# Requesting every weight tile of a two-block fp32 model as two half-tile transfers on one queue

## The chip, the cores and the metric

The kernel runs on one core of a Trainium2 chip. The metric is the time of one execution on the device in microseconds (us), and the median of three executions before the change is 2851.42 us. Times inside an execution come from a hardware profile of one such execution.

## What is computed

The reference runs two stacks of two layers each on 256 tokens of width 1024, all in float32. The first stack ("block 1") mixes Fourier, pooling and attention branches and ends each layer in an expert-choice feed-forward with 16 experts:

```python
def expert_choice_ffn(h, w_router, w_gate, w_up, w_down):
    B, n, D = h.shape
    cap = EC_CAPACITY_FACTOR * n // N_EXPERTS
    logits = jnp.einsum('bnd,de->bne', h, w_router).astype(jnp.float32)
    aff = jax.nn.softmax(logits, axis=-1)
    g, idx = lax.top_k(aff.transpose(0, 2, 1), cap)
    xs = jax.vmap(lambda hb, ib: hb[ib])(h, idx)
    a = jnp.einsum('becd,edf->becf', xs, w_gate)
    u = jnp.einsum('becd,edf->becf', xs, w_up)
    y = jnp.einsum('becf,efd->becd', jax.nn.silu(a) * u, w_down)
...
```

Every expert takes only 32 tokens of each stream, so its three 1024x1024 weight matrices (12 MiB) are read for very little arithmetic. The second stack ("block 2") is dense: a SwiGLU feed-forward, a mixer (an RWKV-like recurrence beside an mLSTM-like branch) and a second SwiGLU feed-forward in each layer, over all 256 tokens.

## The kernel before

All weights lie in DRAM as *tiles*, laid out by the host: 128 rows of 4096 float32 (16 KiB a row, 2 MiB a tile), or of 2048 for the second matrices of block 2's feed-forwards (8 KiB a row, 1 MiB). `build_tiles` (from L2961) lists the 346 tiles in the order in which TensorE uses them: in each layer of block 1 there are 17 tiles for the conditioning, the projections and the output, and then 96 for the experts, four of gate/up and two of down for each; in each layer of block 2 there are 60.

A tile has a place in SBUF to land in: one of six slots of `weight_ring`, or one of a few other places in `constants` and `main` that are free for a time. `place_tiles` (L216) gives each tile, ahead of time, the first place that comes free, and `due` records after which used tile it may be requested. On SyncE (SP) `refill` (L252) waits on the semaphore `used`, which TensorE raises after the last matmul of each tile, and `follow` then calls `issue` for the tiles that are due. So SP asks for a tile as soon as its place is free, several tiles ahead of TensorE, and all of these requests go down SP's one DMA queue. Before the first matmul of a tile TensorE calls `arrived` (L259), which waits on the landing semaphore of that place:

```python
pe.wait_ge(self.landed[self.home[n]].h, 16 * self.turn[n])
```

A transfer adds 16 to it when all of it has landed, and `turn` counts the tiles that the place has had. Each place has a landing semaphore of its own. The last expert tile of each layer is in `split`: it is already requested in two halves with two semaphores (L242 and L244), and TensorE waits for the second half only in the middle of that tile.

`moe_stage` (L1140) is the stage of the experts. TensorE runs 16 matmuls on each gate/up tile (L1190) and 16 on each down tile (L1215), turns the hidden values in between (L1199), and gathers and scatters tokens (L898, L1269). ScalarE and VectorE read its results. Small loads that are not tiles go through `Core.load` (L208), most on SP's queue, some on ScalarE's (ACT).

Of the kernel before, what the change touches and what calls it, by code (L numbers as in the profile page):

```python
# [72 lines left out]
class Core:  # L73
# [164 lines left out]
    def issue(self, sp, n):  # L238

        width, s = self.tiles[n]  # L240
        first = width // 2 if n in self.split else width
        sp.dma_start(self.slot(n)[:, 0:first], s[:, 0:first]).then_inc(self.landed[self.home[n]].h, 16)  # L242
        if first < width:
            sp.dma_start(self.slot(n)[:, first:width], s[:, first:width]).then_inc(self.rest.h, 16)  # L244
            self.rest.count += 16
# [11 lines left out]
                self.follow(sp, n)  # L257

    def arrived(self, pe, n):  # L259
        pe.wait_ge(self.landed[self.home[n]].h, 16 * self.turn[n])  # L260


def bc(ap, axis, n):
# [2892 lines left out]
```

## Time and profile before

| | |
|---|---|
| Median of three runs | 2851.42 us (2847.11 to 2853.93) |
| The profiled execution, its own time | 2847.25 us |
| Its span from first to last instruction | 2845.4 us |
| TensorE busy with matmuls | 2654.6 us, 93% |
| VectorE, ScalarE busy | 39%, 18% |
| Moved by DMA | 691.88 MB, 243 GB/s over the span |

The page cuts the span into 40 slices of 71 us and gives the busy share of each engine, and of the 16 DMA engines, in tenths. The chain of work that ended last is followed back from the last instruction, step by step, to whatever released it. In the lists of waits "<- DMA" means that the landing of a transfer ended the wait. "SPq" is SP's sequencer, which issues the requests: the duration of such a row is the time in which SP issued, not the time of the transfer. "To landing" is the time from the start of the issue to the last of the 16 completions. The DMA share of a stretch is the sum of its packets' durations over 16 engines' time.

### The profile page before, as it was taken

To read this page: it belongs to the slowest core of one execution; us is meant where nothing else is said; L and a number is where in the kernel's file an instruction comes from. 1 tells how busy PE (TensorE), PEld (TensorE's weight loads), DVE (VectorE), ACT (ScalarE), POOL (GpSimd) and SP (SyncE) were. 2 spreads that over 40 slices of the span, in tenths; PEclk is the share of its full clock that TensorE was granted. 3 is DMA by queue.
4 is the path that set the end of the run, shared out by engine and by line. 5 is a ranking of instruction groups with operands and counts; after the bars stand their busy time and mean duration, and the time that the engine had idled before them with its cause. 6 is when DMAs were issued, how large, how long until landed. Compare 5 with 4: busy or idle time off the path is not lost.

```text
span 2845.4 us, 36991 instructions
## 1 busy us (share of the span) xinstructions
PE 2654.6 (93%) x16182; PEld 1719.7 (60%) x16182; DVE 1096.4 (39%) x1932; ACT 513.2 (18%) x1100; POOL 0.2 (0%) x4
## 2 busy tenths in 40 slices
PE   7998999888898998878999999999999999999998
PEld 3764433333576332222685788888668668788884
DVE  2242112111323111101655547655565553664655
ACT  2042111110213110100220312112112122120220
POOL 0000000000000000000000000000000000000000
PEclk9999999999999999999999999999999999999999
DMA  9243899999965999999734533143363363304421
GB/s 366 112 181 152 356 429 427 427 428 428 404 248 231 407 427 427 427 427 427 316 119 170 210 119 120 52 153 124 132 237 133 126 240 119 118 33 148 155 97 74
DMA packets 59408, 691.88 MB, mean 243 GB/s; under 512 B 10384, under 2 KB 13072, under 8 KB 14448
## 3 DMA queue, kind: packets, MB, share of 16 engines
q1 hardware_dynamic: 55408, 685.59, 59.6%
q10 hardware_dynamic: 3840, 3.93, 0.4%
q8 instruction: 128, 2.10, 0.3%
q14 instruction: 32, 0.26, 0.0%
HBM read 688.45 MB, written 1.05 MB: 242 GB/s over the span
## 4 chain that ended last, share of the span: by engine, by line
PE 76%; DMA 19%; DVE 3%; ACT 1%; issue 1%; SPq 0%; DVEq 0%; ACTq 0%
PE banks L1551 17%; PE banks L1949 9%; PE banks L1623 9%; DMA weight_ring<-in_down 9%; DMA weight_ring<-in_gate_up 9%; PE banks L1190 7%; PE banks L1215 3%; PE banks L442 3%; PE banks L991 3%; PE banks L2454 2%; PE banks L2313 2%; PE banks L444 2%; PE banks L1541 2%; PE banks L383 1%; PE banks L898 1%; PE banks L2629 1%
## 5 line engine op out<-in xcount | busy, mean ns | idle before, releaser
L1190 PE MATMUL banks<-weight_ring,main 128*64 128x512 f32 (+1 forms) x1440 | 323.7, 595 | 28.2 <-DMA weight_ring<-in_gate_up 27.6
L1949 PE MATMUL banks<-main,weight_ring 128*128 128x256 f32 x1248 | 274.9, 380 | 0.0
L1949 PEld LDWEIGHTS banks<-main,weight_ring 128*128 128x128 f32 x1248 | 236.3, 190 | 35.9 <-issue 4.5
L1322 DVE TENSOR_TENSOR main<-banks,main 64x512 f32<-64x512 f32 (+1 forms) x64 | 44.3, 692 | 479.7 <-ACT main L1286 479.7
L1190 PEld LDWEIGHTS banks<-weight_ring,main 128*64 128x64 f32 (+1 forms) x1440 | 90.5, 124 | 229.0 <-issue 181.9
L1215 PE MATMUL banks<-weight_ring,main 128*64 128x512 f32 (+1 forms) x704 | 160.7, 600 | 37.7 <-DMA weight_ring<-in_down 37.2
L1710 DVE TENSOR_TENSOR main<-weight_ring 128x1024 f32<-128x1024 f32 (+1 forms) x168 | 158.3, 942 | 67.1 <-PE banks L1623 64.2
L1623 PE MATMUL banks<-weight_ring,main 128*128 128x512 f32 x352 | 158.9, 592 | 0.0
L1551 PE MATMUL banks<-main,constants 128*128 128x256 f32 x640 | 151.4, 380 | 0.3
L1551 PE MATMUL banks<-weight_ring,main 128*128 128x256 f32 x640 | 151.3, 379 | 0.1
L1551 PE MATMUL banks<-weight_ring,constants 128*128 128x256 f32 x640 | 151.2, 379 | 0.0
L1215 PEld LDWEIGHTS banks<-weight_ring,main 128*64 128x64 f32 (+1 forms) x704 | 45.0, 124 | 150.8 <-issue 102.3
L1551 PEld LDWEIGHTS banks<-weight_ring,main 128*128 128x128 f32 x640 | 121.4, 190 | 17.3 <-issue 0.9
L1551 PEld LDWEIGHTS banks<-weight_ring,constants 128*128 128x128 f32 x640 | 121.6, 190 | 16.5
L1327 DVE COPY main<-banks 32x512 f32<-32x512 f32 x48 | 33.1, 690 | 247.3 <-PE banks L1215 246.8
L1551 PEld LDWEIGHTS banks<-main,constants 128*128 128x128 f32 x640 | 118.3, 190 | 16.2 <-DVE main L1710 1.1
L1623 PE MATMUL banks<-main 128*128 128x512 f32 x264 | 119.8, 592 | 0.0
L1663 ACT ACTIVATE constants<-banks 128x256 f32<-128x256 f32 x160 | 61.3, 383 | 296.7 <-PE banks L1551 296.7
L1623 PEld LDWEIGHTS banks<-weight_ring,main 128*128 128x128 f32 x352 | 66.3, 190 | 78.7 <-issue 78.4
L1190 PE MATMUL banks<-main 128*32 128x512 f32 (+1 forms) x384 | 86.9, 595 | 8.2 <-DMA main<-in_gate_up 6.7
L2172 DVE TENSOR_TENSOR main<-banks,tmp 128x256 f32<-128x256 f32 x86 | 35.8, 422 | 133.6 <-PE banks L1949 132.8
L1623 PEld LDWEIGHTS banks<-main 128*128 128x128 f32 x264 | 49.8, 190 | 61.2 <-issue 59.3
(441 smaller groups left out, 3430.6 us busy)
## 6 DMA issues: line engine op xcount, KB each, us to landing
weight_ring<-in_gate_up SPq DMA_DIRECT2D x90, 2048.0 KB, 34.6
weight_ring<-in_f_in SPq DMA_DIRECT2D x44, 2048.0 KB, 7.7
weight_ring<-in_down SPq DMA_DIRECT2D x43, 2048.0 KB, 35.3
main<-in_gate_up SPq DMA_DIRECT2D x24, 2048.0 KB, 33.1
weight_ring<-in_mix_in SPq DMA_DIRECT2D x24, 2048.0 KB, 7.8
weight_ring<-in_ada_w SPq DMA_DIRECT2D x22, 2048.0 KB, 16.3
weight_ring<-in_f_out SPq DMA_DIRECT2D x44, 1024.0 KB, 4.8
constants<-in_gate_up SPq DMA_DIRECT2D x14, 2048.0 KB, 32.1
```

What stands on the lines that cost most here:

```text
L442: return pe.matmul(K.PS[:, c % BANKS, 0:m_], w[:, k, col * P:(col + 1) * P], H[:, k, 0:m_], start=k == 0, stop=k == KC - 1)
L444: return pe.matmul(K.PS[:, c % BANKS, 0:cols], H[:, k, tile * P:(tile + 1) * P], w[:, k, col:col + cols], start=k == 0, stop=k == KC - 1)
L991: m = pe.matmul(K.PS[:, c % 4, 0:n], w[:, k, (c % 4) * P:(c % 4 + 1) * P], mix[:, k, 0:n], start=k == 0, stop=k == KC - 1)
L1190: m = pe.matmul(K.PS[64 * j:64 * j + S * CAP, hf, :], x, w[:, k, j, :], start=kh + k == 0, stop=4 * kh + k == KC - 1, tile_position=(0, 64 ...
L1215: m = pe.matmul(K.PS[64 * j:64 * j + S * CAP, 3 + j, :], hT[:, k, 0:S * CAP], w[:, k % 4, j, :], start=k == 0, stop=k == KC - 1, tile_posi ...
L1541: m = pe.matmul(K.PS[:, 4 + c, g * SEQ:(g + 1) * SEQ], w[:, k, c, g, :], H[:, k, :], start=g + k == 0, stop=g == 1 and k == KC - 1, skip_g ...
L1551: m = pe.matmul(out, a[:, k, t], b[:, k, :], start=begin and k == 0, stop=end and k == 3, skip_group_check=True)
L1623: return pe.matmul(K.PS[:, BANK[i], :], a, b, start=u == 0, stop=u == STEPS - 1, skip_group_check=True)
L1663: K.mark(a_.activation(out, src, ACT.Copy), K.copied)
L1710: K.mark(v.tensor_tensor(out, a, b, ALU.subtract), K.mingled)
L1949: m = pe.matmul(K.PS[:, bank(p), 0:SEQ], wt[:, k, (p % 4) * P:(p % 4 + 1) * P], H[:, k, :], start=k == 0, stop=k == KC - 1)
L2313: m = pe.matmul(K.PS[:, 4 * t + j, 0:SEQ], w[:, k, j * P:(j + 1) * P], mix[:, k, :], start=k == 0, stop=k == KC - 1)
```

## The change

`issue` requests the tile in two column halves with two `dma_start`, one directly behind the other on SP's queue, both on the landing semaphore of the place; `arrived` waits for 32 a tile, so for both halves. In a tile of `split` it is the first half that is cut in two; its second half is requested as before. Nothing else differs.

```diff
         width, s = self.tiles[n]
         first = width // 2 if n in self.split else width
-        sp.dma_start(self.slot(n)[:, 0:first], s[:, 0:first]).then_inc(self.landed[self.home[n]].h, 16)
+        for part in (slice(0, first // 2), slice(first // 2, first)):
+            sp.dma_start(self.slot(n)[:, part], s[:, part]).then_inc(self.landed[self.home[n]].h, 16)
         if first < width:
             sp.dma_start(self.slot(n)[:, first:width], s[:, first:width]).then_inc(self.rest.h, 16)
             self.rest.count += 16
...
     def arrived(self, pe, n):
-        pe.wait_ge(self.landed[self.home[n]].h, 16 * self.turn[n])
+        pe.wait_ge(self.landed[self.home[n]].h, 32 * self.turn[n])
```

The order of the requests on SP at the end of the first layer's experts, before (the numbers behind a name are partitions x elements):

```order
L242 DMA weight_ring<-in_gate_up 128x4096 x4
L242 DMA constants<-in_down 128x4096
L242 DMA weight_ring<-in_down 128x4096
L242 DMA main<-in_down 128x4096
L242 DMA weight_ring<-in_down 128x2048
L244 DMA weight_ring<-in_down 128x2048
L242 DMA weight_ring<-in_ada_w 128x4096 x2
```

The same place in the changed kernel, whose lines are one further down:

```order
L243 DMA weight_ring<-in_gate_up 128x2048 x8
L243 DMA constants<-in_down 128x2048 x2
L243 DMA weight_ring<-in_down 128x2048 x2
L243 DMA main<-in_down 128x2048 x2
L243 DMA weight_ring<-in_down 128x1024 x2
L245 DMA weight_ring<-in_down 128x2048
L243 DMA weight_ring<-in_ada_w 128x2048 x4
```

The order of the tiles is the same, each place is asked for after the same `used`, and every request of 4096 columns has become two of 2048.

## Rows read from the trace of the kernel before

**Rows 1.** The page: TensorE's busy time, DMA by slice, the chain by engine.

```profile
PE 2654.6 (93%) x16182; PEld 1719.7 (60%) x16182; DVE 1096.4 (39%) x1932; ACT 513.2 (18%) x1100; POOL 0.2 (0%) x4
...
DMA  9243899999965999999734533143363363304421
...
PE 76%; DMA 19%; DVE 3%; ACT 1%; issue 1%; SPq 0%; DVEq 0%; ACTq 0%
```

**Rows 2.** Windows: both expert stretches, block 2, and 40 us with full queue.

```profile
core 0: us, PE busy (x) PEld busy (x) DVE busy (x) ACT busy (x) POOL busy (x), PEclk, DMA share, GB/s
...
372.00:721.30 349.30, 309.66 (x1512) 121.29 (x1508) 56.89 (x99) 49.46 (x97) 0.00 (x0) 1.00 1.01 428
...
972.00:1352.60 380.60, 324.07 (x1548) 98.15 (x1545) 41.36 (x72) 35.34 (x71) 0.00 (x0) 1.00 1.01 428
...
1395.00:2845.40 1450.40, 1421.23 (x9061) 1123.87 (x9059) 812.26 (x1295) 275.42 (x548) 0.00 (x0) 1.00 0.37 134
1131.00:1171.00 40.00, 32.48 (x160) 9.92 (x158) 3.87 (x6) 4.80 (x10) 0.00 (x0) 1.00 1.01 427
```

**Rows 3.** TensorE's waits, 372 to 721.4 us: the longest (total, times, longest).

```profile
PE banks L1215 <- DMA weight_ring<-in_down: 17.6, 15, 1.3
```

**Rows 4.** TensorE's waits, 972 to 1352.7 us: the longest.

```profile
PE banks L1215 <- DMA weight_ring<-in_down: 19.5, 14, 4.1
```

**Rows 5.** TensorE in order of time, first layer's last down tiles (start, us).

```profile
721.33 3.65 PE L1215 MATMUL banks<-weight_ring,main 128*64 128x512 f32 x16 [1.20 <-DMA weight_ring<-in_down]
...
728.24 3.65 PE L1215 MATMUL banks<-main 128*64 128x512 f32 x16 [0.69 <-ACT main L1280]
```

**Rows 6.** The same at the second layer's end.

```profile
1352.57 3.63 PE L1215 MATMUL banks<-weight_ring,main 128*32 128x512 f32 x16 [1.18 <-DMA weight_ring<-in_down]
...
1358.34 3.63 PE L1215 MATMUL banks<-weight_ring,main 128*32 128x512 f32 x16 [0.47 <-ACT main L1280]
```

**Rows 7.** DMA packets and SP's queue, 6 to 8 us: 1 KiB rows.

```profile
DMA packets 720, 0.73 MB, mean 364 GB/s; under 512 B 10, under 2 KB 720, under 8 KB 720
...
q1 hardware_dynamic: 720, 0.73, 102.7%
```

**Rows 8.** DMA packets and SP's queue, 600 to 700 us: 16 KiB rows.

```profile
DMA packets 2936, 42.75 MB, mean 427 GB/s; under 512 B 327, under 2 KB 327, under 8 KB 327
...
q1 hardware_dynamic: 2933, 42.70, 100.4%
```

**Rows 9.** First layer's split tile: its two issues, each with us to landing.

```profile
695.60 0.33 SPq L242 DMA_DIRECT2D weight_ring<-in_down  x1
weight_ring<-in_down SPq DMA_DIRECT2D x1, 1024.0 KB, 33.0
695.97 0.43 SPq L244 DMA_DIRECT2D weight_ring<-in_down  x1
weight_ring<-in_down SPq DMA_DIRECT2D x1, 1024.0 KB, 35.1
```

**Rows 10.** Second layer's split tile, in the same way.

```profile
1322.08 0.33 SPq L242 DMA_DIRECT2D main<-in_down  x1
main<-in_down SPq DMA_DIRECT2D x1, 1024.0 KB, 37.9
1322.45 0.74 SPq L244 DMA_DIRECT2D main<-in_down  x1
main<-in_down SPq DMA_DIRECT2D x1, 1024.0 KB, 40.0
```

**Rows 11.** SP in order of time: issues that took long.

```profile
1133.98 4.23 SPq L242 DMA_DIRECT2D weight_ring<-in_down  x1
...
2308.82 12.49 SPq L208 DMA_DIRECT2D constants<-in_vres_up  x1
```

**Rows 12.** The page's DMA issues of block 2's feed-forwards (KB, us to landing).

```profile
weight_ring<-in_f_in SPq DMA_DIRECT2D x44, 2048.0 KB, 7.7
...
weight_ring<-in_f_out SPq DMA_DIRECT2D x44, 1024.0 KB, 4.8
```

## The prediction

> **What bounds the kernel now.** I read the page first. TensorE is busy 93% of the span, but the chain that ended last is only 76% TensorE and 19% DMA, and the slices show where: the DMA line stands at 9 in two long runs, and well below that in the second half [rows 1]. The page's average therefore says nothing of this change; a stretch has to be looked at by itself. The windows give it. From 372 to 721.3 us and from 972 to 1352.6 us, the expert stages of block 1's two layers, the 16 DMA engines have a share of 1.01 and move 428 GB/s, without a gap. TensorE is busy 310 of 349 us and 324 of 381 us there. From 1395 us to the end (block 2) it is the other way round: TensorE 1421 of 1450 us, DMA 0.37 [rows 2].
>
> Next, who waits for whom. In both expert stretches the longest waits of TensorE are ended by the landing of a tile [rows 3, 4]. A tile costs TensorE 3.65 us for its 16 matmuls [rows 5]; it costs the DMA engines 2,097,152 bytes at 428 GB/s, so 4.90 us [rows 2]. The queue is always ahead in requests and always behind in bytes. In such a stretch the end moves by the full amount by which each tile's transfer gets longer, whatever TensorE does. In block 2 no wait of TensorE is ended by a tile; there a transfer may get longer at no price.
>
> How many tiles count? 349.3 us at 428 GB/s are 71.3 tiles and 380.6 us are 77.7, together 149. I end both stretches at the last down tile for which TensorE waits (721.33 and 1352.57 us). The next one is used only after a wait for ScalarE [rows 5, 6]: the few tiles behind it have spare time, and I count nothing for them. Before 372 us and between the stretches the queue has gaps, which take up a slightly longer transfer.
>
> **The change part by part.**
>
> *Rows of half the length.* A tile is 128 rows, eight for each of 16 engines. In 600 to 700 us there are 2,606 large packets and 327 small ones, 8 to 1: an engine moves each row as one packet, and one small packet closes its part of the request [rows 8]. After the change a tile is sixteen packets of 8 KiB and two small ones: nine more packets per engine and tile, for the same bytes. What does a packet cost beyond its bytes? Two rows with full engines give a straight line. From 6 to 8 us, 102.7% of 16 x 2 us are 32.86 us for 710 packets of 1 KiB: 46.3 ns each [rows 7]. From 600 to 700 us, 100.4% of 1,600 us are 1,606 us; less some 3 us for the small ones, that is 615.4 ns for a packet of 16 KiB [rows 8]. The slope is 569.1 ns over 15,360 bytes, 0.03705 ns a byte; 1 KiB takes 37.9 ns of it, and 8.4 ns are left as the price of a packet. Nine of them are 76 ns, 1.5% of a tile. Over 149 tiles: **11.3 us**.
>
> *A check at the right size.* The split tile already comes as two requests of 8 KiB rows in a full queue. Its halves land at 728.60 and 731.07 us in the first layer, at 1359.98 and 1362.45 in the second [rows 9, 10]: 2.47 us apart both times, 4.94 for a tile against 4.90. A landing is given to 0.1 us, so this can't tell 0 from 0.08, but it bounds the cost: below by nothing (a gain has no cause, as the bytes are the same and TensorE waits for both halves), above, if both gaps were read 0.1 too short, by 5.14 - 4.90 = 0.24 us a tile, 36 us in all. I take the 76 ns, which rest on some 3,300 packets and lie inside.
>
> *346 more requests on SP.* An issue takes SP 0.33 us, the one right behind another 0.43 [rows 9]. SP only waits for used places and issues, so 0.8 us a tile against 4.98 us of transfer cost nothing while the queue is full. If that cover were gone, the second half would be 0.4 us late; but behind the first half 2.47 us of data are still moving.
>
> *A fuller queue.* With many requests outstanding, SP was held inside an issue for 4.23 us in the second layer, and for 12.49 us in block 2 [rows 11]. Twice the requests will hold it most of the time in the expert stretches. I cost that at nothing: from 1131 to 1171 us, where several issues in a row took about 4 us, the engines kept a share of 1.01 at 427 GB/s [rows 2], because an SP that is held has a full queue below it. What is queued behind the held issue is the next tile alone, and places come free in that same order. If the queue ran dry instead, TensorE's waits would grow beyond what the pace explains.
>
> *TensorE's wait.* One wait on one semaphore as before, for a larger number: nothing. *Block 2 and the first 300 us:* their tiles get 0.08 us longer where nobody waits: nothing.
>
> **A rule against the change.** The rows show that two half-tile requests behind one another in a full queue land 2.47 us apart, which is the pace of the bytes [rows 9, 10]. The Trainium skill (DMA: Bandwidth & Descriptors, "Anatomy of one DMA — SWDGE (gpsimd) path") gives each DMA, there one issued by GpSimd, a fixed cost of about 2.0 us besides its bytes, mostly completion. Paid in series for 149 more DMAs, that would be an estimate of 298 us by that page. The trace disagrees with it for queued requests: a serial fixed cost would have put the halves over 4 us apart.
>
> **The sum.** 2847.25 us of the profiled execution + 11.3 = 2858.6 us. That execution lies 4.2 us below the median of the runs, which is what will be compared: 2851.42 + 11.3 = **2862.7 us**, 0.40% slower. A measurement of this kernel can tell about 0.2%, 5.7 us, from no change.
>
> **Rivals.**
> 1. *The packet's price is hidden* (not slower: 2851 us). The shares above 1.00 [rows 2, 7, 8] mean that an engine's packets overlap a little: it starts one before the last has ended. If all 8.4 ns lie in that overlap and the path of the bytes sets the 428 GB/s, the halves cost nothing. It decides if the overlap per packet (0.4% of 615 ns, 2.5 ns) reaches the 8.4 ns. For it: 2.47 us is nearer to half of 4.90 than to half of 4.98, within the reading. Against it: with 1 KiB packets the engines are as full and move only 364 GB/s [rows 7], so at that size the price is not hidden. The Trainium skill (the same page, "Specifications") asks only for 512 B or more for line rate; by that rule 8 KiB rows would be free. The rows of 1 KiB disagree with it. Chance 0.15.
> 2. *A request costs more than its packets* (2875 us and more). If an engine pauses between requests, 149 more pauses stand in the path; at 0.24 us each, the upper bound, 2887 us; at 0.14 (a reading 0.05 short at each half), 2872 us. Were requests fully serial, a request to an empty queue, 4.8 us for 1 MiB [rows 12], would be 9.6 for a tile in place of 7.7, about +1.9 us, or 283 us over 149 tiles: 3134 us. That the stretches hold a share of 1.01 across 8 requests in 40 us speaks against any pause now. Chance 0.05, of which 0.01 for the serial end.
> 3. *A shorter fill* (2849 us). Into an empty queue 1 MiB lands after 4.8 us, and the second half 2.47 later makes 7.3, against 7.7 for a whole tile [rows 12]. This would help a tile that is requested late and waited for. In the two stretches the queue is never empty, and elsewhere nobody waits, so at most a few such tiles of 0.4 us count. Chance 0.03.
>
> That the change does nothing (packets cut to the same size anyway) is ruled out by 327 small packets to 2,606 large ones: each large packet is a whole row.
>
> **The numbers.** Chance of the forecast 0.77; its own range 2857 to 2868 us, by 5 us of scatter between runs. Range: down to 2853, which takes in part of rival 1's spread, up to 2872, the middle of rival 2; outside lie about 0.13 below and 0.04 above. Slower by over 0.2%: the forecast less the part that scatter brings under 5.7 us (0.05), plus rival 2: 0.77. Same: rival 1 with that part and most of rival 3: 0.19. Faster: 0.04.
>
> **What would show it.** The profile afterwards should have about 44,000 more packets on SP's queue (346 tiles x 16 engines x 8, with 5,500 small ones besides). In both expert stretches: DMA share still 1.00 to 1.01, but about 422 GB/s; many issues of several us on SP, and so fewer tiles between issue and landing, which then takes well under 35 us [rows 9]. The expert stages end 5.4 and then 11.3 us later, and block 2 lasts as long as before. Wrong: 428 GB/s in the stretches (rival 1), a share below 0.99 there (rival 2, or SP too late), or a wait of TensorE for a tile in block 2.

## The result, and the profile after

The changed kernel takes 2861.77 us (median of 9 runs, 2856.24 to 2869.0) against 2850.89 us (9 runs, 2846.04 to 2856.1) on the same chip: a ratio of 1.004, 95% interval 1.0028 to 1.0052. That is 10.9 us slower (8 to 15 us by the interval); 11.3 were forecast, and the forecast time was 2862.7 us.

The page of the changed kernel, DMA by slice and the packets of SP's queue:

```profile
DMA  9243899999955999999734523034363363303422
...
q1 hardware_dynamic: 105232, 685.61, 60.1%
```

The two runs of 9s stand where they stood in [rows 1]. The queue moves the same bytes in 105,232 packets; before, the page counted

```profile
q1 hardware_dynamic: 55408, 685.59, 59.6%
```

so 49,824 have been added, eight data packets and one small one per engine for 346 tiles.

Windows of the changed kernel, both expert stretches and the same 40 us behind the start of the second (columns as in [rows 2]):

```profile
377.00:726.70 349.70, 306.62 (x1496) 120.02 (x1492) 56.19 (x98) 48.88 (x96) 0.00 (x0) 1.00 1.01 421
...
977.00:1363.00 386.00, 323.16 (x1549) 98.04 (x1549) 41.36 (x72) 36.84 (x75) 0.00 (x0) 1.00 1.01 421
...
1136.00:1176.00 40.00, 32.13 (x162) 10.01 (x160) 3.18 (x5) 4.61 (x10) 0.00 (x0) 1.00 1.01 421
```

The share is still 1.01, so the engines are as busy as in [rows 2], but they move 421 GB/s in place of 428. A tile of 2,097,152 bytes takes 4.98 us and not 4.90. The packets say the same. This is SP's queue from 600 to 700 us, the stretch of [rows 8]:

```profile
DMA packets 5777, 42.11 MB, mean 421 GB/s; under 512 B 640, under 2 KB 640, under 8 KB 640
...
q1 hardware_dynamic: 5773, 42.05, 101.1%
```

Eight large packets to one small one as before, at half the length. 101.1% of 1,600 us, less some 5 us for 640 small packets, over 5,133 large ones are 314 ns each; twice that is 628 ns against 615 before.

How much of this reached the end? TensorE's timeline at both ends of the changed kernel, against [rows 5, 6]:

```profile
728.47 3.65 PE L1216 MATMUL banks<-weight_ring,main 128*64 128x512 f32 x16 [1.22 <-DMA weight_ring<-in_down]
...
735.37 3.65 PE L1216 MATMUL banks<-main 128*64 128x512 f32 x16 [0.69 <-ACT main L1281]
...
1366.33 3.63 PE L1216 MATMUL banks<-weight_ring,main 128*32 128x512 f32 x16 [1.27 <-DMA weight_ring<-in_down]
...
1372.10 3.63 PE L1216 MATMUL banks<-weight_ring,main 128*32 128x512 f32 x16 [0.47 <-ACT main L1281]
```

The last wait for a tile ends 7.14 us later in the first layer and 13.76 us later in the second; the wait behind it is for ScalarE again. Part of this was there before the stretches began. SP's requests for the tile at the start of each stretch, first of the kernel before, then of the changed one:

```profile
352.70 0.33 SPq L242 DMA_DIRECT2D main<-in_gate_up  x1
...
961.04 0.33 SPq L242 DMA_DIRECT2D main<-in_gate_up  x1
```

```profile
354.22 0.80 SPq L243 DMA_DIRECT2D main<-in_gate_up  x2
...
968.43 0.80 SPq L243 DMA_DIRECT2D main<-in_gate_up  x2
```

They lie 1.52 and 7.39 us later, as do the requests at 296 and 934 us, ahead of the last gap in the queue. The stretches themselves have grown by 7.14 - 1.52 = 5.6 and 13.76 - 7.39 = 6.4 us, 12.0 in all, against 5.4 + 5.9 forecast.

The forecast counts tiles from 372 and 972 us on. In the kernel before, the queue was without a gap earlier than that:

```profile
328.00:372.00 44.00, 44.00 (x228) 17.30 (x226) 6.91 (x10) 8.31 (x17) 0.00 (x0) 1.00 1.00 428
940.00:972.00 32.00, 32.00 (x170) 11.69 (x168) 3.86 (x6) 7.60 (x15) 0.00 (x0) 1.00 1.00 424
```

TensorE still had landed tiles to work on there, but in a queue that never pauses a longer transfer delays every transfer behind it, and so the tiles that are waited for later. From 328 to 721.3 us and from 940 to 1352.6 us at 428 GB/s it is 80 and 84 tiles, 164 in place of 149, and at 76 ns each 12.5 us, against 12.0 measured.

The profiled execution after the change took 2869.0 us, the slowest of the nine, and its span is 21.8 us longer than that of before. Most of what the stretches don't explain is TensorE's granted clock. Windows of the changed kernel at three places, then of the kernel before at the first two of them:

```profile
1387.00:1399.00 12.00, 11.79 (x41) 9.96 (x42) 6.42 (x13) 2.22 (x5) 0.00 (x0) 0.75 1.01 418
1652.00:1660.00 8.00, 8.00 (x21) 5.41 (x20) 0.00 (x0) 0.38 (x1) 0.00 (x0) 0.57 0.02 6
2379.00:2387.00 8.00, 8.00 (x21) 5.39 (x20) 0.00 (x0) 0.41 (x1) 0.00 (x0) 0.57 0.01 4
```

```profile
1373.30:1382.20 8.90, 8.75 (x41) 7.75 (x42) 6.36 (x12) 2.15 (x4) 0.00 (x0) 1.00 1.00 423
1635.60:1642.60 7.00, 7.00 (x32) 5.67 (x32) 1.58 (x3) 0.13 (x1) 0.00 (x0) 1.00 0.01 2
```

The same 41 matmuls took 11.79 us at a granted clock of 0.75 and 8.75 us at 1.00: at the second place 21 matmuls took 8 us where 32 had taken 7. That is some 3 us a place, 9 or 10 in all. The 0.75 is a mean of two levels: 0.50 (1.2 GHz) from 1387 to 1391 us and 1.00 (2.4 GHz) again from 1395 us. Ahead of the first place TensorE had been idle for 3.36 us, ahead of the second it was busy without a pause, and in both cases the kernel before did the same and kept its clock; what made it fall in one profile and not in the other is open. A kernel with whole tiles in all but two places a layer shows such a fall too (the last experiment below, where block 2 begins; its clock is 0.51 there):

```profile
1371.00:1378.00 7.00, 6.18 (x15) 5.02 (x16) 6.89 (x15) 2.83 (x7) 0.00 (x0) 0.51 1.01 426
```

So two profiles alone would have given twice the true loss. The medians and the pace within a stretch are what can be compared.

### The profile page after: what moved, and what is told of

The parts are those of the page before. It is cut to its first block, busy times and chain, and to the rows that moved or that the text cites. A ratio compares the mean times of both kernels' runs of the same rounds, so it can differ in the third digit from the quotient of the medians.

```text
span 2867.2 us, 37337 instructions
## 1 busy us (share of the span) xinstructions
PE 2663.6 (93%) x16182; PEld 1727.2 (60%) x16182; DVE 1096.5 (38%) x1932; ACT 513.0 (18%) x1100; POOL 0.2 (0%) x4
## 3 DMA queue, kind: packets, MB, share of 16 engines
q1 hardware_dynamic: 105232, 685.61, 60.1%
HBM read 688.45 MB, written 1.05 MB: 240 GB/s over the span
## 4 chain that ended last, share of the span: by engine, by line
PE 74%; DMA 12%; SPq 9%; DVE 3%; ACT 1%; issue 1%; DVEq 0%; ACTq 0%
PE banks L1552 17%; PE banks L1950 10%; DMA weight_ring<-in_down 9%; PE banks L1624 9%; SPq L243 9%; PE banks L1191 6%; PE banks L1216 3%; PE banks L443 3%; PE banks L992 3%; PE banks L2455 2%; PE banks L2314 2%; DMA weight_ring<-in_gate_up 2%; PE banks L445 2%; PE banks L1542 2%; PE banks L899 1%; PE banks L384 1%
## 6 DMA issues: line engine op xcount, KB each, us to landing
weight_ring<-in_gate_up SPq DMA_DIRECT2D x180, 1024.0 KB, 26.4
```

## The experiments

The theory: a packet costs 8.4 ns besides its bytes, and this counts for the 149 tiles in a full queue that TensorE waits for. Rivals: the request costs, not its packets; the loss comes once, from a queue so full that SP is held; it lies outside the expert stretches. All but the last kernel replace the one `dma_start` by a loop over rectangles of the tile, and `arrived` waits for 16 times the requests that the place has had:

```diff
-        sp.dma_start(self.slot(n)[:, 0:first], s[:, 0:first]).then_inc(self.landed[self.home[n]].h, 16)
+        for rows, cols in self.cuts(n):
+            sp.dma_start(self.slot(n)[rows, cols], s[rows, cols]).then_inc(self.landed[self.home[n]].h, 16)
```

**Which tiles: only the experts', or only the others.**

```diff
+        parts = 2 if n < DEPTH * TILES1 and n % TILES1 >= ROUTED else 1
+        return [(slice(0, P), slice(width * i // parts, width * (i + 1) // parts)) for i in range(parts)]
```

> Only the 192 expert tiles of block 1 are cut into column halves, all other tiles are requested whole as before. Theory (the price lies in the two expert stretches alone): the whole loss of the change, ratio 1.004. Rival (part of it lies at the start or in block 2, by requests or clock): less, down to 1.000.

Measured: 2861.21 us, ratio 1.0034 (1.0024 to 1.0044). Its two stretches run at 421 GB/s:

```profile
377.00:727.00 350.00, 306.01 (x1490) 119.56 (x1486) 56.19 (x98) 48.87 (x96) 0.00 (x0) 1.00 1.01 421
980.00:1357.00 377.00, 316.01 (x1508) 95.74 (x1508) 41.35 (x72) 35.35 (x71) 0.00 (x0) 1.00 1.01 421
```

The counterpart has `1` and `2` exchanged.

> The counterpart: the 154 tiles that are not experts' are cut into column halves, the expert tiles are whole. Theory: nobody waits for these, ratio 1.000 (1 us at most, from the first tiles of each layer). Rival (the loss lies outside the expert stretches): up to 1.004.

Measured: 2854.42 us, ratio 1.0008 (0.9998 to 1.0018). Both together: the loss lies with the expert tiles. The other 154 tiles, cut the same way, cost some 2 us by the ratio, which the interval does not tell from nothing.

**How many packets: quarters and eighths of the columns.**

```diff
+        return [(slice(0, P), slice(width * i // 4, width * (i + 1) // 4)) for i in range(4)]
```

> Every tile as four column quarters (rows of 4 KiB, f_out tiles 2 KiB). Theory (8.4 ns a packet): 27 more packets per engine and tile, 227 ns, over 149 tiles 34 us, ratio 1.012, 5.13 us a tile or 409 GB/s in the expert stretches, block 2 unchanged. Rival (a fixed loss that comes once, from the fuller queue that holds SyncE): about the same loss as with halves, ratio 1.004. Rival (the 11 us of the change come from TensorE's clock or chance): ratio 1.000, 428 GB/s.

Measured: 2889.09 us, ratio 1.0129 (1.0114 to 1.0145). The queue from 600 to 700 us:

```profile
DMA packets 11225, 40.92 MB, mean 409 GB/s; under 512 B 1246, under 2 KB 1246, under 8 KB 11222
...
q1 hardware_dynamic: 11222, 40.87, 102.5%
```

409 GB/s, as computed. A loss that comes once would not have tripled; chance is out as well.

> Every tile as eight column parts (rows of 2 KiB). Theory: 63 more packets per engine and tile, 529 ns, 149 tiles 79 us, ratio 1.028; 5.43 us a tile, 386 GB/s in the expert stretches, DMA share above 1.00 there, although the queue now holds little more than one tile and SyncE is held most of the time. Rival (a queue of about ten requests, 7 us of work, runs dry at times): DMA share below 0.99 in the stretches and a ratio well above 1.03.

Measured: 2937.51 us, ratio 1.0304 (1.0282 to 1.0325). Its two stretches:

```profile
400.00:760.00 360.00, 288.39 (x1377) 111.22 (x1375) 53.42 (x94) 44.43 (x87) 0.00 (x0) 0.99 1.05 386
1000.00:1420.00 420.00, 329.30 (x1556) 99.56 (x1552) 41.44 (x73) 36.46 (x74) 0.00 (x0) 0.99 1.05 387
```

386 GB/s as computed, at a share of 1.05: the engines are never without work. The time is some 8 us longer than forecast (87 against 79). The pace is right, so more than 149 tiles must have counted, and the 164 of the stretches without a gap give it: at 529 ns each they make 87 us. The last tile that TensorE waits for in the second layer is 86.2 us later than before (1352.57 us, [rows 6]), so nearly all of the loss lies ahead of it:

```profile
1438.81 3.63 PE L1221 MATMUL banks<-weight_ring,main 128*32 128x512 f32 x16 [1.69 <-DMA weight_ring<-in_down]
```

The same count makes 37 us for the quarters, where the ratio gives 37.

A cut of the columns does more than shorten the packets: behind half a row the source skips 8 KiB, so a tile is no longer read as one contiguous piece. No run tests this by itself, but the traces speak against it as the cause. Packet by packet, block 2's whole rows of 8 KiB, which lie directly behind one another in DRAM, most often took 309 ns in the kernel before (4,612 of 5,632 packets). The halves of the changed kernel, which don't, most often took 309 ns as well (600 to 700 us), and whole rows of 16 KiB 611 ns before: two halves cost more than one whole either way.

**Request or packet: two requests of whole rows.** Rows keep their 16 KiB and a tile still has two requests. First the upper and the lower 64 partitions:

```diff
+        return [(slice(P * i // 2, P * (i + 1) // 2), slice(0, width)) for i in range(2)]
```

> Every tile is requested as two transfers of 64 whole rows each in place of two column halves: twice the requests, but rows of 16 KiB, so only one more packet per engine and tile (the small closing one). Theory (a packet costs 8.4 ns besides its bytes): 149 tiles x 8.4 ns = 1.3 us, ratio to before 1.0004, 427 GB/s in the expert stretches. Rival (it is the second request that costs, about 76 ns each): 11 us, ratio 1.004, 421 GB/s.

Measured: 3821.83 us, ratio 1.3396 (1.3367 to 1.3424). Neither theory said anything like it. The queue from 900 to 1000 us, inside an expert stretch:

```profile
DMA packets 1674, 21.95 MB, mean 219 GB/s; under 512 B 334, under 2 KB 334, under 8 KB 334
...
q1 hardware_dynamic: 1671, 21.91, 100.7%
```

The engines are busy all the time at half the rate: 100.7% of 1,600 us, less the small packets, over 1,337 large ones are 1.2 us for a packet that took 615 ns. So this run does not answer its question; a second effect, some 85 times as large (34% against 0.4%), covers it. The split was made again with every second row:

```diff
+        return [(slice(i, P, 2), slice(0, width)) for i in range(2)]
```

> Two requests a tile again, now the 64 even rows and the 64 odd rows, so that each request reaches partitions all over SBUF; rows of 16 KiB. Theory (8.4 ns a packet; the loss with contiguous row halves came from their 64 neighbouring partitions): one more small packet per engine and tile, 1.3 us, ratio 1.0004, 427 GB/s and about 615 ns a packet in the expert stretches. Rival (the second request itself costs about 76 ns): ratio 1.004, 421 GB/s. Rival (any request of 64 rows is slow): about 214 GB/s and ratio 1.34 as with contiguous halves.

Measured: 2851.79 us, ratio 1.0007 (0.9995 to 1.0018), and from 600 to 700 us

```profile
DMA packets 3260, 42.74 MB, mean 427 GB/s; under 512 B 651, under 2 KB 651, under 8 KB 651
...
q1 hardware_dynamic: 3256, 42.68, 100.4%
```

Four large packets to each small one now, twice the requests, 427 GB/s as in [rows 8]. A second request alone costs nothing that this can show; the additional packets of the half rows do.

**Why neighbouring rows are slow.**

```diff
+        return [(slice(a, b), slice(0, width)) for a, b in ((32, 96), (0, 32), (96, P))]
```

> Three requests a tile, of the whole rows 32 to 95, then 0 to 31, then 96 to 127. It asks why contiguous row halves (0 to 63, 64 to 127) took 1,230 ns a packet where even and odd rows took 615. Theory (what counts is which partitions lie in one request: 0 to 63 reach only half of the ways into SBUF that 0 to 127 reach, and 32 to 95 reach all): packets of the first request take about 615 ns, those of the two others about 1,230, so a tile takes about 1.5 x 4.9 = 7.3 us, 285 GB/s in the expert stretches. Rival (any request of neighbouring 64 or fewer rows halves the rate): 214 GB/s, 1,230 ns throughout.

Measured, in one run: 3649.57 us, and from 700 to 800 us

```profile
DMA packets 1971, 23.51 MB, mean 235 GB/s; under 512 B 535, under 2 KB 535, under 8 KB 535
```

Between the two forecasts of 214 and 285 GB/s, and nearer to the slow one. The theory's fast packets of some 615 ns are missing: packet by packet, none of the whole rows in these 100 us took less than 0.89 us, and their mean is 1.11 us. Requests of different row sets are in the engines at the same time here, and may hinder each other; that is not shown. The mechanism stays open; shown is only that both contiguous cuts tried were slow and the interleaved one was not.

**A version that beats both?** TensorE waits for whole tiles, so the halves of the change help nobody. In the kernel before one tile a layer is used in halves; a second one was added, the last for which TensorE waits:

```diff
-        K.split.add(len(K.tiles) - 1)
+        K.split[len(K.tiles) - 1] = K.rest
+        K.split[len(K.tiles) - 3] = K.rest2
```

(`split` is now a table from a tile to its second half's semaphore; `rest2` is a new one, and TensorE waits for it in the middle of the tile).

> The kernel before, with one more split tile a layer: the second down tile of expert 14, the last for which TensorE waits, comes as two column halves with a semaphore each, and TensorE starts on the first. Theory: half of its 16 matmuls run before the second half lands, so each layer's experts end 1.8 us sooner, 3.6 us in all less 0.2 us for packets: ratio 0.9988. Rival (the next wait, for ScalarE or for the tile behind, takes it back): ratio 1.000, and the first matmul of expert 15's down tiles is no earlier against the landing of expert 14's.

Measured: 2847.08 us, ratio 0.9989 (0.9979 to 1.0). Its timeline at the first layer's end:

```profile
715.85 3.65 PE L1216 MATMUL banks<-constants,main 128*64 128x512 f32 x16 [1.33 <-DMA constants<-in_down]
719.30 3.63 PE L1216 MATMUL banks<-weight_ring,main 128*64 128x512 f32 x16
...
726.19 3.65 PE L1216 MATMUL banks<-main 128*64 128x512 f32 x16 [0.69 <-ACT main L1281]
```

and at the second layer's:

```profile
1346.85 3.63 PE L1216 MATMUL banks<-constants,main 128*32 128x512 f32 x16 [1.36 <-DMA constants<-in_down]
1350.29 3.63 PE L1216 MATMUL banks<-weight_ring,main 128*32 128x512 f32 x16
...
1356.72 3.63 PE L1216 MATMUL banks<-weight_ring,main 128*32 128x512 f32 x16 [1.14 <-DMA weight_ring<-in_down]
```

Before, the tile ahead began at 716.48 and at 1347.77 us:

```profile
716.48 3.65 PE L1215 MATMUL banks<-constants,main 128*64 128x512 f32 x16 [1.33 <-DMA constants<-in_down]
...
1347.77 3.63 PE L1215 MATMUL banks<-constants,main 128*32 128x512 f32 x16 [1.35 <-DMA constants<-in_down]
```

From there to expert 15's first down tile it was 728.24 - 716.48 = 11.76 us and is 10.34; in the second layer it was 10.57 and is 9.87, where a wait for that tile takes the place of the wait for ScalarE. So 2.1 us are gained of the 3.6 forecast, and the rest is taken back as the rival had it. The ratio agrees with that, but its interval reaches 1.0: a version that is 0.1% faster by its median, which is not shown to be faster.

## Why the prediction was right

*What bounds the kernel.* Right: the two stretches run at a share of 1.01 after the change as before, TensorE waits for tiles there and nowhere else, and tiles cut outside of them cost nothing measurable.

*149 tiles at 76 ns.* The price is right to within the reading: 4.98 against 4.90 us a tile are 0.08 us. The count is some 15 tiles short: the prediction has gaps in the queue up to 372 us and between the stretches, and there were none from 328 and from 940 us on. The full count makes 12.5 us in place of 11.3, and the stretches grew by 12.0. That the medians lie within 0.4 us of the forecast is luck, as their interval is 8 to 15 us; the pace, and the losses with quarters and eighths, are what bear the account out. The line through packets of 1 KiB and 16 KiB gave a price per packet that held at 8, 4 and 2 KiB (421, 409 and 386 GB/s, against 422, 409 and 386 computed before the runs). What had been the weak point, that the check on the split tile could not tell 0 from 0.08 us, is settled by those three sizes.

*Requests on SP at nothing, and the fuller queue at nothing.* Right. SP is held in nearly every issue now, here from 416 to 433 us:

```profile
416.11 8.46 SPq L243 DMA_DIRECT2D weight_ring<-in_gate_up  x2
424.62 4.31 SPq L243 DMA_DIRECT2D main<-in_down  x2
428.97 4.31 SPq L243 DMA_DIRECT2D weight_ring<-in_down  x2
```

and the time from issue to landing fell from 34.6 to 26.4 us (the page's row for the expert tiles):

```profile
weight_ring<-in_gate_up SPq DMA_DIRECT2D x180, 1024.0 KB, 26.4
```

The queue is shorter in bytes and never empty. Even with eighths, where 8.6 us lie between issue and landing, the engines' share stayed at 1.05. The page's chain shows the held issues as if they cost something:

```profile
PE 74%; DMA 12%; SPq 9%; DVE 3%; ACT 1%; issue 1%; DVEq 0%; ACTq 0%
```

SPq stood at 0% and DMA at 19% before [rows 1]. As the engines were full all the while, this is the same wait for bytes under another name: a faster SP would have found no idle engine in these stretches.

*Rival 1, the price hidden by overlap*, is refuted by the pace of 421 GB/s. The shares above 1.00 do grow with the number of packets (1.01, then 102.5% of the queue with quarters, 1.05 with eighths), so part of each packet overlaps, but not enough of it. The Trainium skill (DMA: Bandwidth & Descriptors, "Specifications") asks only for 512 B or more for line rate, and the prediction named that rule there. The traces disagree: rows of 8, 4 and 2 KiB each cost, at 421, 409 and 386 GB/s against 428.

*Rival 2, a request that costs by itself*, is refuted by the even and odd rows: twice the requests at 427 GB/s.

*Rival 3, a shorter fill*, has no place to act, as forecast: no wait of TensorE for a tile appeared outside the stretches.

## What to carry to other kernels

In a stretch where the DMA engines are full and somebody waits for every transfer, price a cut of the rows by packets: take the mean packet at two row lengths from the trace, and multiply the constant part by the added packets and by all transfers between the queue's last gap and the last one that is waited for. The number of requests matters little as long as some are always queued; which partitions one request covers can matter far more, so a tile is not to be cut into blocks of neighbouring partitions without a trial. Where halves are wanted, the one who waits has to be able to start on a half, or they only cost.

## What the runs showed of the hardware

Two requests of 64 neighbouring partitions each halved the rate, 219 GB/s against 427, with all 16 engines busy; 64 partitions in steps of two did not. The Trainium skill (SBUF — State Buffer, "Door 1: The DMA port swizzle") says that DMA bandwidth depends on how many of 16 ports the partitions of a transfer reach, and that partitions 0 to 63 reach one half of them, for about 218 GB/s; the trace agrees for that cut, at 219. By the same rule of the Trainium skill partitions 32 to 95 reach all ports, and the run that began with those did not become as fast as that would make it (235 GB/s against 285), which is left open.

The depth of SP's queue goes with requests more than with bytes: halves, quarters and eighths of a tile took 26.4, 14.4 and 8.6 us from issue to landing, so some 11 to 13 of them were under way each time (26.4 us at 2.49 us a half, 14.4 at 1.28, 8.6 at 0.68). Each of them is nine packets per engine, so whether it is requests or packets that are limited is not told apart here.
